# Two products of a streaming encoder step, split over halves of TensorE's array

### What is the reference?

```python
iscore = jnp.einsum('bthd,bsd->btsh', qi, ki_all, preferred_element_type=jnp.float32) * (IDX_DIM ** -0.5)
iscore = jnp.einsum('btsh,bth->bts', jax.nn.relu(iscore), wi.astype(jnp.float32)) * (N_IDX_HEADS ** -0.5)
...
_, sel = lax.top_k(iscore, topk)
...
probs = jax.nn.softmax(logits, axis=-1).astype(v_all.dtype)
out = jnp.einsum('btkgn,btnkd->btkgd', probs, v_sel)
```

### What does the change do?

Index scores: the second pass (low keys) no longer multiplies 128 rows for each head. The even head uses rows 0 to 63 of the array, with the high part of its queries; the odd head uses rows 64 to 127, with a copy of the high part of its queries that ScalarE makes there (`q_odd`, four heads at a time, in the place of `pt_lo`). The product of the low queries with the low keys, which the 128-row product had included, is gone. Both heads' first passes come first, and then the second passes, head after head for each piece.

Streams' values: weights and moving operand are swapped. The probabilities (64 columns for a key head) are the weights, the values (128 columns) move, and the two key heads write the upper and the lower 64 partitions of one bank, one tile of keys after the other with the heads side by side. The result has queries in rows, so ScalarE copies it to SBUF (`zs_rows`) and a new step, VT, transposes it on TensorE; VectorE's gate product follows VT and not VS. VT of a stream stands behind SS of the next, and SS no longer waits for the values of the stream before. The planner's estimates are changed to match, and so the timetable is another.

```diff
-        out += [("SS", b)] + ([("KS", b + 1)] if b + 1 < NB else []) + [("PS", b), ("VS", b)]
-    return out + [("ZS",)]
+        out += [("SS", b)] + ([("VT", b - 1)] if b else []) + ([("KS", b + 1)] if b + 1 < NB else []) + [("PS", b), ("VS", b)]
+    return out + [("VT", NB - 1), ("ZS",)]
...
         if kind == "HEAD":
+            pe += 3 * (max(n, 256) / 2400 + 0.05)
             for _ in range(2):
-                pe += 2 * (max(n, 256) / 2400 + 0.05)
...
+        q_odd = pt_lo[ID:P].rearrange("p u t -> p (u t)").rearrange("p (h t) -> p h t", h=IH // 2)
...
+                    k, c = pieces(b)
                     for odd in range(2):
                         pe.wait_ge(sem_isum, max(2 * n - 1 + odd, 0))
-                        q = qst[:, 2 * hp + odd]
-                        score_product(b, 4 + 2 * odd, ((q, keys_hi), (q, keys_lo))).then_inc(sem_head_pe, 1)
+                        for x in range(k):
+                            nc.tensor.matmul(ps[:, 4 + 2 * odd + x, 0:c], qst[:, 2 * hp + odd], keys_hi[:, c * x:c * (x + 1)],
+                                             start=True, stop=False)
+                    for x in range(k):
+                        for odd in range(2):
+                            q = q_odd[:, hp] if odd else qst[0:ID, 2 * hp]
+                            last = nc.tensor.matmul(ps[:, 4 + 2 * odd + x, 0:c], q,
+                                                    keys_lo[ID * odd:ID * odd + ID, c * x:c * (x + 1)],
+                                                    start=False, stop=True)
+                            if x == k - 1:
+                                last.then_inc(sem_head_pe, 1)
...
-                    pe.wait_ge(sem_vs_dve, b)
+                    pe.wait_ge(sem_ss_max, b)
...
                     pe.wait_ge(sem_ps_cp, b)
+                    pe.wait_ge(sem_vs_cp, b)
+                    pe.wait_ge(sem_vs_dve, b)
...
-                    pe.wait_ge(sem_ss_max, b + 1)
-                    for kv in range(2):
-                        for t in range(5):
-                            r = P if t < 4 else NS
+                    for t in range(5):
+                        r = P if t < 4 else NS
+                        for kv in range(2):
                             v = (vs[:, t] if t < 4 else vs_new)[:, P * kv:P * kv + P]
-                            last = nc.tensor.matmul(ps[:, 6, 64 * kv:64 * kv + 64], v,
-                                                    pts[0:r, t, 64 * kv:64 * kv + 64], start=(t == 0), stop=(t == 4))
+                            last = nc.tensor.matmul(ps[64 * kv:64 * kv + 64, 5, 0:P], pts[0:r, t, 64 * kv:64 * kv + 64], v,
+                                                    start=(t == 0), stop=(t == 4))
                     last.then_inc(sem_pvs_pe, 1)
+                elif kind == "VT":
+                    b = step[1]
+                    pe.wait_ge(sem_vs_cp, b + 1)
+                    transpose(ps[:, 4, 0:P], zs_rows[:]).then_inc(sem_vt_pe, 1)
...
-                    copy(qv[:, 1024 * step[2]:1024 * step[2] + 1024], qraw[:]).then_inc(sem_qi_hi, 1)
+                    half = step[2]
+                    copy(q_odd[:, 4 * half:4 * half + 4],
+                         qraw[ID:P].rearrange("p (h o t) -> p h o t", h=4, o=2)[:, :, 1])
+                    copy(qv[:, 1024 * half:1024 * half + 1024], qraw[:]).then_inc(sem_qi_hi, 1)
...
+                elif kind == "VS":
+                    act.wait_ge(sem_pvs_pe, n + 1)
+                    act.wait_ge(sem_vt_pe, n)
+                    copy(zs_rows[:], ps[:, 5, 0:P]).then_inc(sem_vs_cp, 1)
...
-                elif kind == "VS":
+                elif kind == "VT":
                     b = step[1]
-                    dve.wait_ge(sem_pvs_pe, b + 1)
+                    dve.wait_ge(sem_vt_pe, b + 1)
                     g = z_s[:, :, NS * b:NS * b + NS]
-                    nc.vector.tensor_tensor(g, ps[:, 6, 0:P].rearrange("p (h q) -> p h q", h=8), g, ALU.mult
+                    nc.vector.tensor_tensor(g, ps[:, 4, 0:P].rearrange("p (h q) -> p h q", h=8), g, ALU.mult
```

More of the change, by code:

```diff
@@ L390, in ready @@
             if kind == "SS":
-                return max(early, last("VS", "ZZ", "HEAD"))
+                return max(early, last("SS", "ZZ", "HEAD"))
             return early
@@ L394, in ready @@
             _, b, hp = step
-            need = [last("IK"), end(("QI", b, hp // 4)), end(("HEAD", b, hp - 1)) - 0.5, last("ZZ", "VS", "SEL")]
+            need = [last("IK"), end(("QI", b, hp // 4)), end(("HEAD", b, hp - 1)) - 0.5, last("ZZ", "VT", "SEL")]
             older = BLOCKS.index(b) - 2
@@ L407, in ready @@
             recent = sorted(done[s][1] for s in done if s[0] == "S")[-2:]
-            return max(last("QQ"), last("KK"), last("ZZ", "VS", "HEAD", "ISCS"), recent[0] - 1.0 if len(recent) > 1 else 0)
+            return max(last("QQ"), last("KK"), last("ZZ", "VT", "HEAD", "ISCS"), recent[0] - 1.0 if len(recent) > 1 else 0)
         if kind == "PT":
@@ L414, in ready @@
         if kind == "PS":
-            return end(("SS", step[1]))
+            return max(end(("SS", step[1])), last("VT"))
         if kind == "VS":
             return done[("PS", step[1])][1]
+        if kind == "VT":
+            return done[("VS", step[1])][1]
         if kind == "CHUNKS":
@@ L469, in run @@
         elif kind == "VS":
-            pe += 0.8
+            pe += 1.3
+            act = max(act, pe + HOP) + 0.35
+        elif kind == "VT":
+            pe += 0.15
             dve = max(dve, pe + HOP) + 0.32
@@ L478, in run @@
         elif kind in ("QI", "QQ", "IKS", "QS"):
-            a, d = {"QI": (1.1, 1.3), "QQ": (0.65, 0.9), "IKS": (0.65, 1.5), "QS": (1.9, 2.7)}[kind]
+            a, d = {"QI": (1.7, 1.3), "QQ": (0.65, 0.9), "IKS": (0.65, 1.5), "QS": (1.9, 2.7)}[kind]
             act = max(act, now) + a
@@ L661, in build @@
         (sem_z_out, sem_qqs_ld, sem_ss_pe, sem_ss_max, sem_ss_nb, sem_ss_exp, sem_ss_norm,
-         sem_ps_tr, sem_ps_cp, sem_pvs_pe, sem_vs_dve, sem_zs_out) = semaphores(
-            "z_out qqs_ld ss_pe ss_max ss_nb ss_exp ss_norm ps_tr ps_cp pvs_pe vs_dve zs_out")
+         sem_ps_tr, sem_ps_cp, sem_pvs_pe, sem_vs_cp, sem_vt_pe, sem_vs_dve, sem_zs_out) = semaphores(
+            "z_out qqs_ld ss_pe ss_max ss_nb ss_exp ss_norm ps_tr ps_cp pvs_pe vs_cp vt_pe vs_dve zs_out")
         (sem_o_ms, sem_o_rt, sem_fin, sem_fin_out, sem_dve_chain, sem_pool_chain) = semaphores(
@@ L728, in build @@
         top8 = sb("top8", [P, 8])
+        zs_rows = sb("zs_rows", [P, P])
         o_ssq = sb("o_ssq", [P, 5, PAIRS])
@@ L1428, in index_step @@
                         pe.wait_ge(sem_ps_cp, before(step, "PS"))
-                        pe.wait_ge(sem_vs_dve, before(step, "VS"))
+                        pe.wait_ge(sem_vs_dve, before(step, "VT"))
+                    k, c = pieces(b)
                     for odd in range(2):
                         pe.wait_ge(sem_isum, max(2 * n - 1 + odd, 0))
-                        q = qst[:, 2 * hp + odd]
-                        score_product(b, 4 + 2 * odd, ((q, keys_hi), (q, keys_lo))).then_inc(sem_head_pe, 1)
+                        for x in range(k):
[9 more added lines that the diff above has]
+                                last.then_inc(sem_head_pe, 1)
                 elif kind == "HS":
```

### What does the profiler show before the change?

The page is one execution under the profiler, slowest core; times in us unless marked ns, Lnnn a source line. Parts: engine busy times, 40 slices in busy tenths (PEclk is TensorE's granted clock), DMA queues, the critical chain, the costliest instruction groups (busy, mean ns, idle before and its releaser), DMA issues.

```text
span 2158.6 us, 29639 instructions
## 1 busy us (share of the span) xinstructions
PE 2108.5 (98%) x11309; PEld 1850.4 (86%) x11309; DVE 1558.9 (72%) x2343; ACT 851.0 (39%) x1217; POOL 459.0 (21%) x201
## 2 busy tenths in 40 slices
PE   6999999999999999999999999999999999999997
PEld 6999999999999988788887777788788787888886
DVE  8887778888888877988586677899996544252105
ACT  7543333333333454334454344542323444342222
POOL 0000000000000023333332333233344322343331
PEclk9999999999999999999999999999999999999999
DMA  6442332222322446445365353323324433367344
GB/s 254 156 154 103 124 111 85 85 95 88 110 85 85 168 152 139 155 139 148 101 171 168 119 171 102 114 89 108 106 98 141 147 110 113 109 207 269 134 159 160
DMA packets 169548, 287.76 MB, mean 133 GB/s; under 512 B 43584, under 2 KB 97856, under 8 KB 169280
## 3 DMA queue, kind: packets, MB, share of 16 engines
q1 hardware_dynamic: 169408, 285.86, 40.6%
HBM read 244.25 MB, written 41.56 MB: 132 GB/s over the span
## 4 chain that ended last, share of the span: by engine, by line
PE 84%; DVE 10%; issue 2%; ACT 1%; DMA 1%; SPq 0%; POOL 0%; DVEq 0%; ACTq 0%
PE ps L1291 31%; PE ps L1358 25%; PE ps L1392 18%; PE ps L1413 5%; PE ps L1462 2%; DVE isc L2229 2%; DVE top L2228 2%; PE ps L1264 2%; DVE w_lo L1909 1%; PE ps L1529 1%; DMA conv<-in_x_prompt 1%; ACT w_hi L1561 1%; DVE isc L2216 0%; PE ps L1509 0%; DVE F L2300 0%
## 5 line engine op out<-in xcount | busy, mean ns | idle before, releaser
L1243 POOL TENSOR_TENSOR w_lo<-w_raw,w_hi 128x1024 fp32r<-128x1024 f32 x186 | 456.4, 2454 | 1653.9 <-ACT w_hi L1561 1653.9
L1291 PE MATMUL ps<-xop,w_hi 128*128 128x320 f32 x3424 | 758.5, 311 | 25.8 <-DVE w_lo L1909 17.5
L1358 PE MATMUL ps<-act_parts,w_hi 128*128 128x512 f32 x1952 | 619.6, 398 | 2.9 <-POOL w_lo L1243 1.8
L1561 ACT ACTIVATE w_hi<-w_raw 128x1024 fp32r<-128x1024 f32 x346 | 366.0, 1058 | 598.0 <-PE ps L1392 193.5
L1291 PEld LDWEIGHTS ps<-xop,w_hi 128*128 128x128 f32 x3424 | 575.9, 189 | 28.1 <-DVE w_lo L1909 22.6
L1291 PE MATMUL ps<-xop,w_lo 128*128 128x320 f32 x1712 | 530.9, 310 | 0.0
L1358 PEld LDWEIGHTS ps<-act_parts,w_hi 128*128 128x128 f32 x1952 | 361.9, 188 | 86.7 <-issue 4.1
L1358 PE MATMUL ps<-act_parts,w_lo 128*128 128x512 f32 x976 | 386.2, 396 | 0.0
L1392 PE MATMUL ps<-w_hi,act_parts 128*128 128x512 f32 x1024 | 337.1, 397 | 2.1 <-ACT nat L1722 1.8
L1291 PEld LDWEIGHTS ps<-xop,w_lo 128*128 128x128 f32 x1712 | 323.6, 189 | 0.0
L1392 PEld LDWEIGHTS ps<-w_hi,act_parts 128*128 128x128 f32 x1024 | 192.7, 188 | 49.0 <-ACT nat L1722 2.2
(11 more groups left out here) (198 smaller groups left out, 1976.9 us busy)
## 6 DMA issues: line engine op xcount, KB each, us to landing
w_raw<-in_w_in SPq DMA_DIRECT2D x244, 512.0 KB, 4.5
w_raw<-in_w_out SPq DMA_DIRECT2D x72, 512.0 KB, 5.1
conv<-in_x_prompt SPq DMA_DIRECT2D x17, 512.0 KB, 5.9
conv<-z_mix SPq DMA_DIRECT2D x28, 256.0 KB, 3.8
qraw<-z_qi SPq DMA_DIRECT2D x24, 256.0 KB, 4.5
x<-in_x_a SPq DMA_DIRECT2D x8, 640.0 KB, 9.4
fin_x<-in_x_prompt SPq DMA_DIRECT2D x10, 512.0 KB, 8.1
out<-o_nat SPq DMA_DIRECT2D x10, 512.0 KB, 2.8
```

What stands on the lines that cost most here:

```text
L1243: nc.gpsimd.tensor_tensor(w_lo[:, r], weight_source(h), w_hi[:, r].bitcast(F32), ALU.subtract).then_inc(sem_w_lo, 1)
L1291: last = nc.tensor.matmul(ps[:, bank, 0:HALF_A], wt[:, o % RING, k], xop[:, u, part, k], start=(start and k == 0 and wt is w_hi and part = ...
L1358: last = nc.tensor.matmul(ps[:, bank, 0:T_B], wt[:, r, k % 8], a[:, k], start=(k == 0 and wt is w_hi and a is act_hi), stop=(k == KT - 1 a ...
L1561: return nc.scalar.activation(out, in_, ACT.Copy)
```

### How long did it take before?

| | |
|---|---|
| median of three executions | 2161.11 us |
| span of the profiled execution | 2158.6 us |
| TensorE matmul (PE) busy | 2108.5 us, 98% |
| VectorE (DVE) busy | 1558.9 us, 72% |
| ScalarE (ACT) busy | 851.0 us, 39% |
| chain that ended last, share of PE | 84% |
| chain, share of DVE | 10% |
| PE busy within 800 to 1420 us, where index scores and stream attention lie | 615.42 of 620 us |
| DVE busy within 800 to 1420 us | 482.10 us |

### What did the forecast say?

TensorE, busy 98% of the span, was taken to bound the kernel; 12 us from index scores and 6 us from streams' values sum to 18 us saved, giving 2143 us, range 2134 to 2158.

### Did it help?

New time over old: 1.0050, so close to no change.

The changed kernel takes 2174.32 us (median of five executions, 2168.22 to 2176.37) against 2161.11 us in the same rounds: a ratio of 1.0050, 95% interval 1.0034 to 1.0067. It is slower, by some 11 to 13 us. The profiled execution took 2174.32 us, with a span of 2172.5 us; before, the span was 2158.6 us.

The account below looks back on a forecast made before the run.

Parts of the forecast that it names:

- The first step: Whole kernel: TensorE, busy 98% of the span, bounds it; its savings come off almost one for one if DVE and ACT keep up.
- The second step: Index scores, second passes: 64-row halves stream together, 80 of 160 matmuls disappear, about 15.7 us scaled, 12 us counted.
- the values save 6 us: Streams' values: twenty records fall from 2.59 to 1.4 to 2.2 us, a transpose adds 0.11; 2 to 9 us saved, 6 counted.
- the extra copies and the rows turned back a step later: Extra ACT copies and later transposes of rows: off the path while TensorE has projection work; no cost counted.
- The rival that was named: 64-row halves don't overlap, loads cost 0.1 us on each of 160 matmuls, streams give nothing: 2175 us; slower given 0.06.

### Why was the prediction wrong?

The prediction said 2143 us, 18 less, and the kernel became about 13 us slower. The main cause is a collision on VectorE that the change of the planner's estimates made. In the new timetable the last selection rounds of block 7 (slots up to 980, before 956) stand among sixteen subtractions for the output projection (slots 970 to 977), which take 18.2 us in the chain. ScalarE waits for the late mask with a query copy that stands ahead of work for TensorE; TensorE stands still for 15.1 us, and then runs 6 us at 1.2 instead of 2.4 GHz. With those subtractions cut to 8 of 512 columns, the changed kernel went from 0.50% slower than the kernel before to 0.23% faster, 16 us. With only the planner's estimates changed and no product, the kernel before became 15.4 us slower and waited 15.0 us at the same place.

Of the 31 us between forecast and measurement the collision makes some 16 and the index scores some 15 (12 saved in the forecast, 2.7 lost in the trace). Waits for the index scores' bank add some 3, and the values came out some 3 better than forecast.

Point by point:

- The first step was that TensorE bounds the kernel, so that what it saves comes off the end as long as VectorE and ScalarE keep up. This is the step that failed: they didn't keep up, with the mask 51 us later and ScalarE idle for 18.5 us ahead of the query copy. TensorE was 98% busy because the timetable had been laid so that the others were done in time. The change lowers the estimate of TensorE's work for two heads from four matmuls to three, has ScalarE begin after all of it, and adds to ScalarE's query copy; the planner answers by spreading the index scores and moving the last selection 24 slots later. The planner's cost per slot has no term for the sixteen subtractions, so it saw no conflict. The diff showed the estimates, and the prediction counted none of their effects.

- The second step was that the index scores save 12 us, because two 64-row products stream together. This failed too, by its price. They do start together (both start at 1111.97 us), and 160 matmuls in 31.4 us became 80 pairs in 24.8. But a pair of 384 columns takes 0.28 us where one full matmul takes 0.178, so a pair saves 0.08 us, not 0.178. At both boundaries between full and half-height matmuls about 0.095 us is lost: the last full matmul before a pair takes 0.24 to 0.33 us to the next start, by its width, and not 0.15 to 0.23, and the first full one behind it 0.34 and not 0.24. With 48 steps this is +4.7 us in the first passes and 48 x 0.095 = 4.6 us in the projection behind, against 6.6 saved: a loss of 2.7 us in TensorE time. The Trainium skill, TensorEngine Tiling (Array Packing), section Key Properties, says that changing the tiling mode drains TensorE and that different tiles work in parallel; this trace agrees with both, with 0.095 us for a boundary and 0 to 0.01 us between the starts of a pair.

- The prediction gave no price to the order of the passes, and in the old timetable it cost more than the boundaries. With the split alone in the old timetable the kernel was 11 us slower; with the order alone, four full products as before, 9 us. The even head's score is now complete only after the odd head's first pass, and that waits for the odd head's bank. ScalarE and VectorE of consecutive heads so stand in one ring with TensorE, of 0.73 + 0.7 + 1.0 + 1.3 + 1.3 us. It shows as thirteen or fourteen waits of up to 0.5 us and, beyond that, as first passes that stretch by some 5 us. The new timetable, with its index scores spread wider, has less of it: five such waits of 3.3 us in all, of which one at 880 us (1.9 us) is also there, and longer, with the estimates changed alone, and first passes that grow by no more than the boundaries cost. With the collision removed the change is 5 us faster than the kernel before. No single run measured the share of the index scores in that timetable.

- That the values save 6 us was right in kind and too small: a step went from 2.59 to 1.39 us, and over eight streams and with the new transposes this is 9.6 us less in the trace with the values swapped alone. That swap alone made the kernel 0.61% faster (0.44 to 0.77%), which is 13 us. The prediction had priced the new twenty records at 1.4 to 2.2 us and counted some 1.7. It had taken the overlap from half-width products of 264 columns at 0.13 us against 0.27 for a full one; that 0.27 is the busy time of one record, and the starts of full ones are 0.22 us apart in the trace before, as are those of successive half-width pairs, so the overlap read from it holds.

- That the extra copies and the rows turned back a step later lie off the path held for the streams: with the values swapped alone no step of theirs waited for more than 1.1 us.

- The rival that was named, halves that don't overlap, was wrong about the cause. That its 2175 us came close to the 2174 us measured is luck, and its own sum (0.1 us on 160 matmuls, on 2161) gives 2177. Both products overlap, the index pairs in part, and most of the time was lost elsewhere.

Laid side by side, the traces before and after differ by 13.9 us: idle time +16.1, first passes +4.7, projections B and output together +8.8 (the boundaries, and stretches at half clock: the one above and two of 3.4 us behind waits at 880 and 1275 us), transposes +1.1, second passes -6.6, values -10.4; the rest is 0.2. With both products and the old estimates the collision was gone, and the kernel was still 0.14% slower (0.04 to 0.23%), and the ring was back: fourteen waits, and first passes of 41.4 us against 41.0 with the index scores split alone.

A wait of 5 us ahead of the first index scores, at about 808 us, is in the traces of three of the four runs in the old timetable (the order alone, the values swapped alone, both products) and not in the fourth (the index scores split alone) nor in the kernel before. It is not the products' own. In those three, two of VectorE's six subtractions from 792 us took 2.89 us each while GpSimd ran its own, and the low part of the keys was begun 5 us later; in the other traces all six took 0.68 us, GpSimd's subtraction 6.4 us in place of some 2.4, and TensorE waited 1.8 us. What decides between the two is open. Spans of single traces differ by some 3 to 5 us for it; the ratios above are from all executions.

### What carries over to other kernels?

Where a planner lays the order, a change of its cost estimates is a change of the kernel: compare the two timetables slot by slot and look for work that it does not price before counting what the instructions save. Before two accumulations are interleaved so that they can run side by side, look at when the first of them is complete and who waits for it: a result held back until the other's buffer is free may close a ring between the engines. And half-array products paid here where a step consists of many of them in a row (twenty records of the values, with weights and moving operand swapped as well) and not where one or two pairs stand between full-size matmuls.

### What did the runs show of the hardware?

- A pair of half-height F32R matmuls of 384 columns took 0.28 us together, one full-height 0.178; each change between full and half height added about 0.095 us.
- VectorE's subtraction of 512 columns with two operands in SBUF takes 0.68 us, and up to 2.89 while GpSimd runs its own subtraction. In the timeline of GpSimd after the change,

```profile
1680.35 5.22 POOL L1250 TENSOR_TENSOR w_lo<-w_raw,w_hi 128x1024 fp32r<-128x1024 f32 x2 [6.08 <-ACT w_hi L1583]
1686.08 2.91 POOL L1250 TENSOR_TENSOR w_lo<-w_raw,w_hi 128x1024 fp32r<-128x1024 f32 x1 [0.50 <-ACT w_hi L1583]
```

  these lie across VectorE's four subtractions from 1682.31 us, which took 7.23 us instead of 2.50. At 2.50 for four, the sixteen would have taken 10 us and not 18.2 (an estimate from these rows). The Trainium skill, GPSIMD Engine Reference, section Specifications, names SBUF interfaces that GpSimd shares with VectorE, with contention for VectorE's instructions of two SBUF inputs; the trace agrees, with 2.89 us against 0.68. Near 792 us the contention fell out either way with the same instructions:

```profile
792.39 3.69 DVE L1909 TENSOR_TENSOR act_parts<-conv,act_parts 128x512 fp32r<-128x512 f32 x6
```

  in the kernel before, and with the order of the passes alone

```profile
791.92 8.12 DVE L1918 TENSOR_TENSOR act_parts<-conv,act_parts 128x512 fp32r<-128x512 f32 x6
```

- After 15 us without work TensorE ran some 6 us at a granted clock of 0.50, in the changed kernel; starts 0.43 us apart show it.
